# Values of every head projected in that head's own slots, and SiLU on ScalarE where no HGRN projection runs

**Trace summary.** How to read it: one execution, slowest core, us unless ns; L and a number is a source line. 1 busy time by engine, 2 the same in 40 slices (tenths; PEclk the granted TensorE clock), 3 DMA queues, 4 the chain that set the end, 5 groups by cost and what they waited for, 6 DMA issues and landing times.

```text
span 2822.5 us, 46149 instructions; the slowest of 8 cores (2799.2 to 2822.5 us)
## 1 busy us (share of the span) xinstructions
PE 2338.3 (83%) x14452; PEld 1181.9 (42%) x14712; DVE 1361.5 (48%) x2642; ACT 1310.2 (46%) x2124; POOL 804.3 (28%) x924
## 2 busy tenths in 40 slices
PE   2568677777589999999987777878668999999997
PEld 1235344533344444444444533445333444444443
DVE  3667777777532322222226767677763232222222
ACT  4745757566542423232336575756665132232221
POOL 0244767566410000000005466655651000000000
PEclk9789799988799999999998978999888999999999
DMA  8554454543456565564526435355223656565453
GB/s 254 118 91 91 88 101 81 114 88 72 113 150 194 169 195 186 194 187 149 179 76 128 87 75 111 69 102 96 55 93 119 215 153 218 167 195 188 149 172 127
DMA packets 138637, 381.67 MB, mean 135 GB/s; under 512 B 12448, under 2 KB 35232, under 8 KB 135968
## 3 DMA queue, kind: packets, MB, share of 16 engines
q1 hardware_dynamic: 111904, 300.04, 33.6%
q0 software_dynamic: 26496, 78.65, 16.8%
HBM read 421.64 MB, written 74.45 MB: 176 GB/s over the span
## 4 chain that ended last, share of the span: by engine, by line
PE 68%; ACT 11%; DVE 7%; issue 7%; DMA 4%; POOL 2%; DVEq 0%; another core or an unknown queue 0%; SPq 0%; ACTq 0%; POOLq 0%
PE pj L762 57%; PE pj L794 3%; DVE u_s L1533 3%; PE pA L777 2%; DMA rh_s<-ada_w 1%; ACT L1280 1%; ACT hT_s L1120 1%; ACT rh_s L1280 1%; DMA rh_s<-w_up_b 1%; PE pO L910 1%; ACT L1300 1%; PE pO L899 1%; PE pj L813 1%; DMA tn_s<-ada_w 1%; ACT rsh_s L1300 1%
## 5 line engine op out<-in xcount | busy, mean ns | idle before, releaser
L762 PE MATMUL pj<-hT_s,rh_s 128*128 128x512 bf16 x3448 | 767.0, 381 | 20.3 <-ACT hT_s L1120 11.7
L762 PEld LDWEIGHTS pj<-hT_s,rh_s 128*128 128x128 bf16 x3520 | 345.3, 98 | 437.4 <-issue 28.6
L1799 DVE TENSOR_TENSOR rh_s<-pj,u_s 128x512 bf16<-128x512 f32 x220 | 152.2, 692 | 572.8 <-PE pj L762 490.0
L762 PE MATMUL pj<-rh_s 128*128 128x512 bf16 x1725 | 390.4, 379 | 3.7 <-DVE rh_s L1799 1.9
L1408 ACT ACTIVATE u_s<-pj 128x512 f32<-128x512 f32 x220 | 130.7, 594 | 454.2 <-PE pj L762 453.9
L762 PEld LDWEIGHTS pj<-rh_s 128*128 128x128 bf16 x1760 | 171.5, 98 | 209.2 <-issue 3.0
L1533 DVE SCALAR_TENSOR_TENSOR u_s<-u_s,g_s,pP 128x128 f32<-128x128 f32 x624 | 216.1, 346 | 79.4 <-PE pP L835 17.9
L762 PE MATMUL pj<-hT_s,hw_s 128*128 128x512 bf16 x934 | 227.4, 395 | 17.2 <-ACT kt_s L1126 11.8
L762 PE MATMUL pj<-hT_s,gw_s 128*128 128x512 bf16 x589 | 202.2, 499 | 17.2 <-ACT rsh_s L1300 11.0
L1706 DVE SCALAR_TENSOR_TENSOR rr_s<-pj,small_s,rr_s 128x512 f32<-128x512 f32 x96 | 72.1, 751 | 212.7 <-PE pj L762 207.3
L762 PE MATMUL pj<-hT_s,rr_s 128*128 128x512 bf16 x608 | 160.3, 404 | 2.9 <-issue 0.9
(11 more groups left out here) (183 smaller groups left out, 3545.1 us busy)
## 6 DMA issues: line engine op xcount, KB each, us to landing
rh_s<-w_up_b SPq DMA_DIRECT2D x220, 512.0 KB, 4.1
rh_s<-w_down_b SPq DMA_DIRECT2D x80, 704.0 KB, 4.1
w_up_b<-w_up POOLq DMA_DIRECT2D x44, 512.0 KB, 7.0
tn_s<-ada_w POOLq DMA_DIRECT2D x80, 256.0 KB, 7.7
rh_s<-w_out_b SPq DMA_DIRECT2D x40, 512.0 KB, 4.5
rr_s<-xT SPq DMA_DIRECT2D x8, 2048.0 KB, 11.2
ro_s<-rope SPq DMA_DIRECT2D x32, 512.0 KB, 4.9
w_down_b<-w_down POOLq DMA_DIRECT2D x16, 704.0 KB, 7.3
```

The lines of the kernel that those rows point to most:

```text
L762: i = pe.matmul(po[:, :], lhsT=w[:, kc, :], rhs=src[:, kc, :], start=(kc == 0), stop=(kc == nk - 1))
L1799: ve.tensor_tensor(out=act[:, j, :], in0=pu[:, :], in1=gate[j % 2], op=ALU.mult).then_inc(s["pj_dve"], 1)
```

**Old kernel.**

| what | value |
|---|---|
| time, median of 3 runs | 2846.85 us (2821.64 to 3131.27) |
| the profiled execution | 2823.66 us, span of its slowest core 2822.5 us |
| TensorE busy | 2338.3 us, 83% |
| VectorE busy | 1361.5 us, 48% |
| ScalarE busy | 1310.2 us, 46% |
| GpSimd busy | 804.3 us, 28% |
| chain of work that ended last | TensorE 68%, ScalarE 11%, VectorE 7%, issue 7%, DMA 4% |
| mean granted TensorE clock of the cores | 0.929 to 0.943 |

**Reference program.**

```python
def token_mixers(h, p, s0_h, s0_r, pos):
    proj = h @ p["w_in"]
    qa, zf, zb, ia, ga, qb, kb, vb, gb = jnp.split(proj, IN_OFFSETS, axis=-1)
    lg_f, k_f = hgrn_gate(zf, p["lb"][0])
    lg_b, k_b = hgrn_gate(zb, p["lb"][1])
    o_a, S_a = bidirectional_scan(heads(silu(qa), H_A), k_f, k_b, heads(ia, H_A), lg_f, lg_b, s0_h)
    o_a = head_norm(o_a, p["hgrn_norm"], center=False) * silu(ga)
    qh, kh = heads(qb, H_B), heads(kb, H_B) * (DK_B ** -0.5)   # rope_2d on both for the sample
    o_b, S_b = bidirectional_scan(qh, kh, kh, heads(vb, H_B), gam_f, gam_b, s0_r)
    o_b = head_norm(o_b, p["ret_norm"], center=True) * silu(gb)
    return jnp.concatenate([o_a, o_b], axis=-1) @ p["w_out"], S_a, S_b

def layer(x, cond, s0_h, s0_r, pos, p):        # two layers, then a last rmsnorm
    h = rmsnorm(x, p["norm_mix"]) * (1.0 + sc_m) + sh_m
    y, S_a, S_b = token_mixers(h, p, s0_h, s0_r, pos)
    x = x + g_m * y
    h = rmsnorm(x, p["norm_ffn"]) * (1.0 + sc_f) + sh_f
    gate, up = jnp.split(h @ p["w_up"], 2, axis=-1)
    return x + g_f * ((silu(gate) * up) @ p["w_down"]), S_a, S_b
```

**Change tried.** Weights of values are laid out and loaded for one head (128 columns) in place of two. In each head's own slots 32 matmuls of 128 columns project its values, into one bank in place of two; copying (ScalarE) or centring (VectorE) them is likewise one head per slot. In slots whose projected item is not HGRN, ScalarE evicts the output gate with SiLU, and the VectorE multiply is gone; VectorE's reduction for the centring is placed as an instruction of its own ahead of the subtraction. The functions of a slot are cut in parts; the order of what they issue stays otherwise as it was.

```diff
-        self.value = self.gate if self.gate is not None and item(self.gate)[1] % 2 == 0 else None
+        self.value = self.gate
...
-        rvw = RR[:, 14848:16896].rearrange("p (k c) -> p k c", c=256)
+        rvw = RR[:, 14848:15872].rearrange("p (k c) -> p k c", c=128)
-        hvw = sb("hvw_s", [128, KC, 256], BF16)
+        hvw = sb("hvw_s", [128, KC, 128], BF16)
...
             def values(l, t):
-                j = Slot(t).gate
-                if j is None or item(j)[1] % 2 == 1:
+                j = Slot(t).value
+                if j is None:
                     return
...
-                pw.wait_ge(hvw_in if kind == 0 else rvw_in, 16 * (l * 2 + h // 2 + 1))
-                for half in range(2):
-                    key = ("v%d" % half, l, j)
-                    po = wait_bank(key)
-                    for c in range(2):
-                        c0 = b * TB + (2 * half + c) * 128
-                        for kc in range(KC):
-                            m = pe.matmul(po[:, c * 256:(c + 1) * 256], lhsT=hT[:, kc, c0:c0 + 128], rhs=w[:, kc, :],
-                                          start=(kc == 0), stop=(kc == KC - 1))
-                    m.then_inc(s["pj_full"], 1)
+                pw.wait_ge(hvw_in if kind == 0 else rvw_in, 16 * (l * 4 + h + 1))
+                key = ("v", l, j)
+                po = wait_bank(key)
+                for c in range(4):
+                    c0 = b * TB + c * 128
+                    for kc in range(KC):
+                        m = pe.matmul(po[:, c * 128:(c + 1) * 128], lhsT=hT[:, kc, c0:c0 + 128], rhs=w[:, kc, :],
+                                      start=(kc == 0), stop=(kc == KC - 1))
+                m.then_inc(s["pj_full"], 1)
...
             def centred_values(l, t):
...
-                for half in range(2):
...
-                    mine(ve.tensor_reduce(out=vm[:, half, :], in_=pv, axis=AX.X, op=ALU.add))
-                    after_mine()
...
+                pv = full(key).rearrange("p (c k) -> p c k", k=128)
+                vw.wait_ge(own_dve, mean_at[0])
+                ve.scalar_tensor_tensor(out=Vr[:, b * 4:b * 4 + 4, (h % 2) * 128:(h % 2) * 128 + 128],
+                                        in0=vm[:, :].unsqueeze(2).to_broadcast([128, 4, 128]), scalar=-1.0 / 128.0,
+                                        in1=pv, op0=ALU.mult, op1=ALU.add).then_inc(s["pj_dve"], 1)
...
             def output_silu(l, t):
                 j = Slot(t).out
-                if j is None:
+                if j is None or Slot(t).hgrn_proj is None:
                     return
...
             def load_hgrn_values(l, m):
-                src = win_d[l, :, W_HV + m * 2048:W_HV + m * 2048 + 2048]
-                po.dma_start(out=hvw[:, :, :], in_=src.rearrange("p (k c) -> p k c", c=256)).then_inc(hvw_in, 16)
+                src = win_d[l, :, W_HV + m * 1024:W_HV + m * 1024 + 1024]
+                po.dma_start(out=hvw[:, :, :], in_=src.rearrange("p (k c) -> p k c", c=128)).then_inc(hvw_in, 16)
```

More of the change, by code:

```diff
@@ L189, in tensor_groups @@
     g = []
[L190 to L202, removed]
+    w = Slot(t)
+    if Slot(t).hgrn_proj is not None:
+        g += one("t3", l, w.second)
+        g += one("t2", l, w.first)
+        g += one("g", l, w.out)
+        g += one("q", l, w.hgrn_proj)
+        g += one("zb", l, w.hgrn_proj)
+        g += one("zf", l, w.hgrn_proj)
+        g += one("a", l, w.ret_second)
+        g += one("ss", l, w.sum)
+        g += one("v", l, w.value)
+        g += [("ada",) + x for x in ada_of(l, t)]
+    else:
+        g += one("t3", l, w.second)
+        g += one("t2", l, w.first)
+        g += one("g", l, w.out)
+        g += one("q", l, w.ret_proj)
+        g += one("k", l, w.ret_proj)
+        g += one("rk", l, roped(l, w.ret_proj))
+        g += one("rq", l, roped(l, w.ret_proj))
+        g += one("a", l, w.ret_second)
+        g += one("ss", l, w.sum)
+        g += one("v", l, w.value)
+        g += [("ada",) + x for x in ada_of(l, t)]
     return g
@@ L208, in scalar_groups @@
     g = []
[L209 to L218, removed]
+    w = Slot(t)
+    if Slot(t).hgrn_proj is not None:
+        g += one("t3", l, w.second)
+        g += one("t2", l, w.first)
+        g += one("g", l, w.out)
+        g += one("zb", l, w.hgrn_proj)
+        g += one("q", l, w.hgrn_proj)
+        g += one("zf", l, w.hgrn_proj)
+        g += one("ss", l, w.sum)
+        g += one("v", l, plain(l, w.value))
+    else:
+        g += one("t3", l, w.second)
+        g += one("t2", l, w.first)
+        g += one("g", l, w.out)
+        g += one("q", l, w.ret_proj)
+        g += one("k", l, w.ret_proj)
+        g += one("ss", l, w.sum)
+        g += one("v", l, plain(l, w.value))
     return g
@@ L224, in vector_groups @@
     g = []
[L225 to L231, removed]
+    w = Slot(t)
+    if Slot(t).hgrn_proj is not None:
+        g += one("g", l, w.out)
+        g += one("q", l, w.hgrn_proj)
+        g += one("a", l, w.ret_second)
+        g += one("v", l, w.ret_value)
+        g += [("ada",) + x for x in ada_of(l, t)]
+    else:
+        g += one("q", l, roped(l, w.ret_proj))
+        g += one("k", l, roped(l, w.ret_proj))
+        g += one("rk", l, roped(l, w.ret_proj))
+        g += one("rq", l, roped(l, w.ret_proj))
+        g += one("a", l, w.ret_second)
+        g += one("v", l, w.ret_value)
+        g += [("ada",) + x for x in ada_of(l, t)]
     return g
@@ L566, in build_program @@
         Vp = sb("vp_s", [128, 4, 256], BF16)
-        vm = sb("vm_s", [128, 2, 4], F32)
+        vm = sb("vm_s", [128, 4], F32)
         um = {2: sb("um2_s", [128, 4], F32), 3: sb("um3_s", [128, 4], F32)}
@@ L681, in first_of, with vkey @@
             return j if (n // 2) % 2 == 0 else j - 10
[L683 to L687, removed]
+        def vkey(l, j, b):
+            return ("v", l, j - j % 5 + ORDER1[l].index(b))
         def s1_item(l, j):
@@ L700, in head_outputs_before, with values_before @@
                 return (l - 1, (6 + n) * 5 + 4)
+            return None
+        def values_before(l, j):
+            n = j // 5
+            if n >= 4:
+                return (l, (n - 4) * 5 + 4)
+            if l > 0:
+                return (l - 1, (4 + n) * 5 + 4)
             return None
@@ L714, in build_program @@
         prev_hgrn, prev_ret = before(hgrn_items), before(ret_items)
-        prev_v = {}
-        for half in range(2):
-            prev_v.update(before([("v%d" % half,) + k for k in ret_items if item(k[1])[1] % 2 == 0]))
+        prev_v = before([("v",) + k for k in ret_items])
         kept = [k[1] for k in C.of if k[0] == "kr"]
@@ L824, in state_sums @@
                 if kind == 1 and b > 0:
-                    pw.wait_ge(s["pj_dve"], C("pj_dve", vkey(l, j, b, 1)))
+                    pw.wait_ge(s["pj_dve"], C("pj_dve", vkey(l, j, b)))
                 else:
-                    pw.wait_ge(s["pj_act"], C("pj_act", vkey(l, j, b, 1)))
+                    pw.wait_ge(s["pj_act"], C("pj_act", vkey(l, j, b)))
                 if kind == 1 and b == 0:
@@ L878, in scores, with outputs @@
                 m.then_inc(s["at"], 1)
-            def outputs(l, t):
+            def outputs(l, t, part):
                 j = Slot(t).out
@@ L887, in outputs @@
                 v = (Vh if kind == 0 else Vr)[:, b * 4:b * 4 + 4, (h % 2) * 128:(h % 2) * 128 + 128]
-                if (l, j) in prev_o:
+                if part == 1 and (l, j) in prev_o:
                     pw.wait_ge(s["oc"], C("oc", prev_o[(l, j)]))
@@ L894, in outputs @@
                     pw.wait_ge(s["qd"], C("qd", (l, j, 1)))
-                    pw.wait_ge(s["pj_dve"], C("pj_dve", vkey(l, j, b, 1)))
+                    pw.wait_ge(s["pj_dve"], C("pj_dve", vkey(l, j, b)))
                 pw.wait_ge(s["R2"], C("R2", (l, s1_item(l, j))))
-                for c in range(4):
+                for c in range(4 if part == 1 else 0):
                     for d in range(2 if kind == 0 else 1):
@@ L903, in outputs @@
                 R1 = (R1h if kind == 0 else R1r)[:, b * n:(b + 1) * n, :]
-                for stage, d in ((2, d1), (3, 1 - d1)):
+                for stage, d in ((2, d1), (3, 1 - d1))[part - 1:part]:
                     if stage == 3:
@@ L911, in outputs @@
                                       rhs=q[:, c * w:(c + 1) * w], start=False, stop=(stage == 3 and c == n - 1))
-                m.then_inc(s["o"], 1)
+                if part == 2:
+                    m.then_inc(s["o"], 1)
             def proj_block(l, j):
@@ L955, in ret_key, with rotate @@
                     project(rw[:, 1, :, :], proj_block(l, j), ("k", l, j))
-            def rotate(l, t):
+            def rotate(l, t, gg):
                 j = Slot(t).ret_proj
@@ L961, in rotate @@
                     return
-                for g, src in (("k", tk), ("q", tq)):
+                for g, src in ((gg, tk if gg == "k" else tq),):
                     pw.wait_ge(s["pj_act"], C("pj_act", (g, l, j)))
@@ L995, in slot @@
                 gate_b(l, t)
```

(134 more changed lines are left out.)

5 lines of the change are left out of this document (2 added, 3 removed).

**Effect.** The edit saved 0.58% of the run time.

The changed kernel takes 2815.8 us (median; 2808.36 to 3151.77) where the kernel before, beside it, takes 2839.2 us. The ratio is 0.9942 of before, 95% interval 0.992 to 0.9964. That is 16 us less (0.58% of the 2824 us of the profiled execution before), with 10 to 23 us in the interval. The forecast was 36 us less.

What follows compares the result with a forecast made beforehand. No engine was taken as full: a ring of four engines in fixed order, TensorE most used, bounds the slots. Terms -18, -10 and -8 us sum to -36 from about 2825, so 2790 us, range 2735 to 2850.

Steps and rivals of the forecast that it cites:

- -18 us for moved value work: Value matmuls in all slots: 40 slots lose 1.83 us each, 40 others gain it; net -18 us expected.
- -10 us for the clock: Heads without values: denser TensorE work should hold the clock nearer full, estimated at -10 us.
- -8 us for VectorE: Output gate multiply leaves VectorE in 40 of 80 output slots, 27 us of work, perhaps a third on the path: -8 us.
- the outcome within 2%: Whole kernel: time within 2% of before, chance 0.55; faster by over 2% had 0.32, slower by over 2% 0.13.
- Price of a value matmul: TensorE: a 128-column value matmul takes half of the 256-column one's 114 ns, 57 ns; total TensorE work should stay.
- -55 us where work is taken away: The 40 slots that lose 1.83 us of value work (73 us): three quarters expected on the path, -55 us.
- +37 us where it is added: The 40 slots that gain 1.83 us of value work: half expected to fall into idle time, +37 us.
- ScalarE: Output gate: SiLU should cost what Sigmoid did, 0.60 us, with a 1.28 us table load already paid every slot.
- The way to the other side: Saved value work lies idle; added work and centring ending slots of heads 1 and 3 delay the next: +73 us, 2898 us.

**Why the prediction was too large.**

The forecast was a sum of three terms, -18 us for moved value work, -10 us for the clock, -8 us for VectorE: -36 us. Measured were -16 us. The sign and the outcome within 2% were right, the size was not.

- **Main cause of what was measured.** The gain is VectorE's time, and it needs the moved values: with the values alone moved the kernel took 0.9993 of before, with SiLU as well 0.9942, and with a multiply put back on VectorE in SiLU's slots 1.003. The multiply put back was costlier than the old one (0.85 us in the mean, not 0.69), so the 1.003 says more than the gain. Layer 1 is the clean place: its slots 5 to 38 (a slot is one step of the software pipeline, in which one of the 40 items of a layer is projected) took 544.7, 536.1 and 543.2 us in these three kernels, by cores 0 to 3, so the gain went back with the multiply. There lie 7 to 9 of the 14 us that SiLU brought on top of the moved values; in those of layer 0 it brought nothing (529.3 and 529.3 us), and for what lies outside the slots 5 to 38 the multiply's part is not shown. With the multiply came back VectorE's short wait for ScalarE's gate, so its time and its wait were not told apart. Most of the change, the even spread of the value work, is worth nothing by itself.
- **Price of a value matmul: right.** At 128 columns it was forecast as half of 114 ns, and it took 56 ns in the chain and 61 ns over a stretch. Total value work rose only from 156.7 to 166.6 us.
- **The step that failed: "-55 us where work is taken away, +37 us where it is added, net -18 us".** The net of moving the values, in which the -10 us for the clock is contained too, measured -2 us (0.9993, interval 0.9982 to 1.0004). One fraction was used for all slots. But in the retention slots the value matmuls stand almost wholly in the loop that sets the slot's length, in the heads that give work and in those that take it: -1.60 and +1.62 us a slot in the changed kernel. In the HGRN slots neither direction counted for much: -0.18 and +0.09 us with the values alone moved. And the stage behind the last projection, which was in no term, took 4.4 us more in layer 0 and 1.8 in layer 1 of the changed kernel, 6.0 and 1.7 with the values alone moved.
- **The clock, -10 us: only one side was counted.** The clock did rise in slots that got work (0.84 to 0.94 in five HGRN slots of head 1), but it fell where work was taken (1.00 to 0.90 in five of head 2 in layer 0), and TensorE's busy time there stayed, 63.77 us before and 63.62 after. (In layer 1 the same five kept their clock, 0.93, and TensorE's busy time fell from 69.6 to 63.9 us.) With the HGRN value matmuls issued twice, 76 us more of them, the mean clock of the cores was 0.952 to 0.965 instead of 0.934 to 0.948, and the kernel took 0.9962 of before: a nearly full clock did not make it faster than the changed kernel.
- **VectorE's multiply, -8 us: too small with moved values, too large without.** It left 50 slots, not 40 (80 multiplies became 30), 34 us of work and not 27, and the third of 27 us is 9, not 8. Alone that brought 2 us (0.9992), on top of moved values 14 us (0.9942 against 0.9993). "On the path for a third" is no property of the multiply: it depends on which loop ends last in a slot.
- **ScalarE: right.** SiLU took 597 ns like Sigmoid, and the table loads at that line went from 80 to 78 at 1283 ns.
- **The way to the other side, +73 us by work held up at the end of slots of heads 1 and 3: right for half of them.** The slots with the values of retention heads 1 and 3 did pay nearly in full, 1.62 us each; those of HGRN heads 1 and 3 paid 0.12 us, and those of retention heads 0 and 2 gave as much back, 1.60 us.

What stays open is why the two halves gain some 12 us more together than one after the other (0.9942, where 0.9992 and 0.9993 alone would make 0.9985; the intervals leave 4 to 20 us). Half of it lies in ten slots of layer 1 (20 to 29), which took 170.1 us before, 168.9 with SiLU alone, 166.4 with values alone and 159.1 with both. There a fuller clock without SiLU did much of the same: doubled HGRN value matmuls in its place brought them to 161.1 us. But that kernel as a whole took 0.9987, so the clock is not shown to be the cause of the rest. That before the change another loop than VectorE's ended last in the slots with full value work is argued, not shown.

**What to carry to other kernels.**

Before spreading work evenly over the stages of a pipeline, look for it in the chain of waits in each kind of stage: where it stands in the loop that sets the stage's length, it costs the same wherever it is put, and only its sum counts; where it stands in none, taking it away gains nothing. Price a saving by the loop that remains when all parts of the change are in, and test the parts singly and together, since here 0.9992 and 0.9993 made 0.9942. Count both sides of the clock: the stretch that loses work can lose the full clock too.

**What the runs showed of the hardware that was not expected.**

- TensorE's busy time was nearly kept in one place when its work changed: in five HGRN slots of layer 0 it was busy 63.77 us with value work of two heads at a granted clock of 1.00, 63.62 us with that of one head at 0.90, and 64.80 us with one head's issued twice at 1.00. In the same slots of layer 1 it fell from 69.6 to 63.9 us at an unchanged 0.93 (mean of 8 cores) when one head's work was taken away. The traces hold two levels of the clock, 0.50 and 1.00 of full speed (1.2 and 2.4 GHz); a mean between them is time spent at either.
- With longer work on VectorE TensorE was slower: with 1.4 us more of reductions in each retention slot the clock in five of them was 0.89 instead of 0.97, and TensorE was busy 59.73 us instead of 54.24, with no matmul added. 52 us of reductions so cost 64 us.
- A VectorE multiply of 128x512 floats with both operands in SBUF took 684 ns at the median, as one with an operand in PSUM did (687 in the mean). But of 50, on core 0, 14 began while an operation of GpSimd ran, and 11 of these took 805 to 2371 ns; none of the other 39 took over 693 ns. With one operand in PSUM, in the kernel with the values alone moved, all 24 that began so took at most 692 ns. The mean of 853 ns comes from those 11.
